# Five matmul operands moved to new byte offsets from the weight ring

## The diff under test

Five distances from the weight ring change, all else staying where it was relative to its base. `X` begins 64 instead of 32 bytes past a multiple of 512. `REG` moves up by 160 bytes, so `hid` begins at 256 past instead of 96, and with it everything placed from `REG`. `T0` is moved 96 bytes further than `REG`, so `merged` begins at 352 past; `T1` another 64, so `attn_x` begins at 416 past; `hgrn_x` another 32, at 448 past. `x_res` and `y` move with `T0`. Every engine's instructions, their order and their waits are the same as before; only their source lines are one less, since one line of the placement is gone.

```diff
-        cursor[0] += 32
+        cursor[0] += 64
         X = place("X", [P, DT, 2 * S], R32)
-        cursor[0] += 32
         mx, mx1, negm, den, es = [place(n, [P, 2, 4]) for n in ("mx", "mx1", "negm", "den", "es")]
         lbc = place("lbc", [P, 6, HGH])
-        REG = (cursor[0] + 63) // 64 * 64 + 32
+        REG = (cursor[0] + 63) // 64 * 64 + 192
...
-        T0 = REG + NP1 * KB
-        T1 = T0 + 31 * KB
+        T0 = REG + NP1 * KB + 96
+        T1 = T0 + 31 * KB + 64
         attn_x = place("attn_x", [P, 8, 2 * S], R32, at=T1)
-        hgrn_x = place("hgrn_x", [P, 8, 2 * S], R32, at=T1 + 16 * KB)
+        hgrn_x = place("hgrn_x", [P, 8, 2 * S], R32, at=T1 + 16 * KB + 32)
...
-        x_res = place("x_res", [P, DT, S], at=REG + 90 * KB)
-        y = place("y", [P, DT, S], at=REG + 74 * KB)
+        x_res = place("x_res", [P, DT, S], at=REG + 90 * KB + 96)
+        y = place("y", [P, DT, S], at=REG + 74 * KB + 96)
         hid = place("hid", [P, 24, 2 * S], R32, at=REG)
```

## The program it belongs to

```python
# first block
h = rmsnorm(x, g_pre_mix) * (1 + scale1) + shift1
proj = h @ w_in                       # 2048 x 9472: q, k, v, the recurrence's q, f, i, g, two gates
y_a = sliding_window_attention(...) @ w_attn_proj
y_h = (rmsnorm(hgrn2_recurrence(...)) * sigmoid(g_h)) @ w_hgrn_proj
y = (sigmoid(gate_a) * y_a + sigmoid(gate_h) * y_h) @ w_out
x = x + gate1 * rmsnorm(y, g_post_mix)
g_ffn, u_ffn = split(h2 @ w_ffn_in)   # 2048 x 11264
x = x + gate2 * rmsnorm((silu(g_ffn) * u_ffn) @ w_ffn_out, g_post_ffn)
# second block: the same skeleton with block attention, a windowed pool and a convolved FFN
x = x + concat(a, m) @ w_out_2
x = x + conv_ffn(rms_norm(x, ffn_norm_g_2), w_up, conv_w, conv_b, w_down)
```

## The kernel as it stood

| | |
|---|---|
| median of 3 runs | 2672.72 us (2672.32 to 2673.97) |
| the profiled execution | 2670.3 us, of which the span from first to last instruction is 2668.2 us |
| TensorE matmul rows busy | 2550.4 us, 96% of the span, 14954 matmuls |
| VectorE busy | 1833.6 us, 69% |
| ScalarE busy | 1312.6 us, 49% |
| mean granted TensorE clock | 0.978 of full speed |
| HBM read | 547.14 MB, a mean of 206 GB/s with the 2.11 MB written |

### Its profile

How to read it: one execution, slowest core, us unless ns; L and a number is a source line. 1 busy time by engine, 2 the same in 40 slices (tenths; PEclk the granted TensorE clock), 3 DMA queues, 4 the chain that set the end, 5 groups by cost and what they waited for, 6 DMA issues and landing times.

```text
span 2668.2 us, 41905 instructions
## 1 busy us (share of the span) xinstructions
PE 2550.4 (96%) x14954; PEld 2233.3 (84%) x14954; DVE 1833.6 (69%) x2249; ACT 1312.6 (49%) x1693; POOL 31.1 (1%) x36
## 2 busy tenths in 40 slices
PE   4899989999997999999999989999999999999997
PEld 4888868888786888888888867888888888888886
DVE  6789997777787555676555565566677774477764
ACT  1345556566444444434444454545555554455542
POOL 0000000000000000000000000030000000000000
PEclk9699999999998999999999989999999999999999
DMA  9898974555683666798666546544555556555564
GB/s 377 306 337 305 320 266 142 165 154 158 205 293 114 189 189 189 245 304 263 189 189 190 186 137 182 174 150 150 174 176 188 190 189 197 187 175 188 190 202 134
DMA packets 491943, 550.69 MB, mean 206 GB/s; under 512 B 18776, under 2 KB 448864, under 8 KB 491840
## 3 DMA queue, kind: packets, MB, share of 16 engines
q1 hardware_dynamic: 489840, 542.10, 63.0%
q0 software_dynamic: 2000, 7.22, 0.9%
HBM read 547.14 MB, written 2.11 MB: 206 GB/s over the span
## 4 chain that ended last, share of the span: by engine, by line
PE 80%; DVE 9%; issue 5%; ACT 3%; DMA 1%; SPq 1%; DVEq 0%; ACTq 0%; POOL 0%
PE psg L1841 75%; PE pss L1841 5%; DVE w_lo L1174 2%; DVE gate_acc_mix L1155 2%; ACT w_hi L664 1%; DVE first_acc L1252 1%; SPq L528 1%; DMA stage<-in_w_ada 1%; DVE proj L1138 0%; DVE Pq L1389 0%; ACT X L745 0%; DVE decay L1378 0%; DVE decay L1391 0%; DVE decay L1377 0%; DMA raw<-in_w_in 0%
## 5 line engine op out<-in xcount | busy, mean ns | idle before, releaser
L1841 PE MATMUL psg<-X,w_hi 128*128 128x512 f32 x4512 | 1581.6, 395 | 21.3 <-issue 14.7
L1174 DVE TENSOR_TENSOR w_lo<-raw,w_hi 128x1024 fp32r<-128x1024 f32 x832 | 1007.8, 1229 | 633.6 <-ACT w_hi L664 625.5
L664 ACT ACTIVATE w_hi<-raw 128x1024 fp32r<-128x1024 f32 x832 | 867.0, 1057 | 834.0 <-PE psg L1841 785.0
L1841 PE MATMUL psg<-X,w_lo 128*128 128x256 f32 x4512 | 1251.0, 282 | 0.0
L1841 PEld LDWEIGHTS psg<-X,w_hi 128*128 128x128 f32 x4512 | 844.4, 189 | 198.7 <-issue 20.1
L1841 PEld LDWEIGHTS psg<-X,w_lo 128*128 128x128 f32 x4512 | 856.3, 190 | 12.2 <-issue 1.4
L1841 PE MATMUL psg<-hid,w_hi 128*128 128x512 f32 x1664 | 581.4, 394 | 0.2 <-issue 0.2
L1841 PE MATMUL psg<-hid,w_lo 128*128 128x256 f32 x1664 | 458.1, 279 | 0.0
L1841 PEld LDWEIGHTS psg<-hid,w_hi 128*128 128x128 f32 x1664 | 309.5, 187 | 71.6 <-issue 0.6
L1841 PEld LDWEIGHTS psg<-hid,w_lo 128*128 128x128 f32 x1664 | 312.0, 188 | 3.6
L649 ACT ACTIVATE half<-psg 128x512 f32<-128x512 f32 x205 | 119.0, 580 | 10.3 <-PE psg L1841 10.1
(11 more groups left out here) (302 smaller groups left out, 1545.7 us busy)
## 6 DMA issues: line engine op xcount, KB each, us to landing
raw<-in_w_in SPq DMA_DIRECT2D x212, 512.0 KB, 4.5
raw<-in_w_ffn_in SPq DMA_DIRECT2D x176, 512.0 KB, 3.9
raw<-in_w_up SPq DMA_DIRECT2D x176, 512.0 KB, 5.0
raw<-in_w_ffn_out SPq DMA_DIRECT2D x88, 512.0 KB, 4.6
raw<-in_w_down SPq DMA_DIRECT2D x88, 512.0 KB, 3.4
gate_w_mix<-in_w_ada SPq DMA_DIRECT2D x160, 256.0 KB, 5.3
stage<-in_w_ada SPq DMA_DIRECT2D x64, 512.0 KB, 10.3
raw<-in_w_out SPq DMA_DIRECT2D x64, 512.0 KB, 4.5
```

Source lines behind the costliest of these rows:

```text
L664: nc.scalar.activation(w_hi[:, half_slot(j, p), :, :], raw[:, slot_of(j, p), :, :], ACT.Copy).then_inc(hi_ready, 1)
L1174: nc.vector.tensor_tensor(w_lo[:, hs, :, :], raw[:, slot_of(j, p), :, :], w_hi[:, hs, :, :].bitcast(F32), ALU.subtract).then_inc(raw_used, 1)
L1841: return nc.tensor.matmul(out_, l, r_, start=start, stop=stop)
```

## Expected

The prediction took TensorE's big matmuls into `psg` to bound the kernel; +7.0 us for `X` and 0 for everything else, on the median of 2672.7 us, gave 2680 us, with 2640 to 2712 us to hold 8 in 10.

## Timing with the edit

Run time stayed within half a per cent, up by 0.29%.

The changed kernel takes 2679.86 us (median of 9 runs, 2678.61 to 2682.28), the kernel before 2672.32 us in the 9 runs beside them (2671.40 to 2673.97). The ratio is 1.0029, with a 95% interval of 1.0019 to 1.0040: slower by 7.5 us. The profiled execution took 2679.43 us, 9.1 more than that of before.

The account below looks back on a forecast made before the run.

Parts of the forecast that it names:

- The bound: Whole kernel: TensorE's big matmuls into `psg` bound it, so nearly every nanosecond on a pair appears in the total.
- `X`'s term: Matmul pairs on `X`, 32 to 64 bytes: 1.55 ns more on each of 4512 pairs, +7.0 us.
- main step: Pairs on `X`: at 64 they cost midway between the known 347.5 ns at 32 and 350.6 at 96, 349.05.
- The other four tiles' 0: Pairs on `hid`, `merged`, `attn_x`, `hgrn_x`, together 2176: they keep 350.6 ns at their new distances, 0 us.
- The forecast's own condition: All tiles: `X` pairs between 348.5 and 350 ns, the rest within 1 ns of before; 2676 to 2686 us, 31%.
- nothing else moved: VectorE's products and loads into gate slots: no price for their new addresses, 0 us; half-clock pairs stay at 640 ns.
- Nothing changes: All pairs: the 3.1 ns between `X` and `hid` belong to something other than distance; 2672.7 us, chance 14%.
- The cost climbs: All five tiles: 3.1 ns more per 64 bytes of distance, +27.3 us, 2700 us, chance 14%.
- Multiples of 64 are bad: Pairs on `X`, `hid`, `hgrn_x`: colliding more at multiples of 64, +73 us, 2745 us, chance 9%.
- Faster: Pairs on `X`: cost may dip at 64, a quarter of the excess gone gives 2648 us, all 2573; chance 32%.

Follow-up runs that it names:

- experiment 5: Against the kernel before: `w_lo` 64 bytes later, all five tiles 64 past from `w_hi` and 0 from `w_lo`; 2640.6 us, ratio 0.9881.
- Experiment 7: Against the changed kernel: `X` put back to 32 past, the other four tiles left as changed; 2673.98 us, ratio 1.0006 (0.9997 to 1.0015).
- experiment 1: Against the kernel before: all five tiles placed 32 bytes past a multiple of 512 from the weight ring; 2666.53 us, ratio 0.9980.
- experiment 2: Against the kernel before: `X` placed at 96 and the four other tiles at 160; 2678.2 us.
- experiment 3: Against the changed kernel: weight ring moved up 32 bytes, tiles' addresses kept, so distances are 32, 224, 320, 384 and 416; 2672.25 us.
- experiment 4: Against the kernel before: `w_lo` moved 64 bytes away from `w_hi`, `X` at 160 from `w_hi` and 96 from `w_lo`; 2689.31 us.
- experiment 6: Six kernels against the kernel before: `w_lo` moved by 32, 96, 128, 160, 192 or 224 bytes, `X` at 0 from it; 2658.95 to 2687.62 us.

## Afterwards

### Why the prediction was right

**The bound** held in most of the long jobs from up1a on, and not everywhere. The prediction took a busy TensorE in 120 to 330 us (205.68 of 210 us) as a sign that a pair's time appears in the total there too. The chain that ended last in that stretch, by line, first of the kernel before, then of the changed one, says otherwise:

```profile
by line: issue 28.9%; PE psg L1841 18.9%; DVE gate_acc_mix L1155 15.6%; DVE w_lo L1174 6.6%; ACT w_hi L664 3.9%; DMA raw<-in_w_in 2.7%; DVE proj L1138 2.6%; ACT probs L884 1.9%; DVE probs L1473 1.7%; DVE mx L1464 1.6%; ACT probs L882 1.6%; 
```

```profile
by line: PE psg L1840 45.3%; issue 14.2%; DVE gate_acc_mix L1154 8.4%; PE pss L1840 3.2%; DMA raw<-in_w_in 3.1%; ACT w_hi L663 2.9%; PE pss L2036 2.5%; DVE w_lo L1173 2.3%; PE pss L2046 2.1%; ACT probs L883 1.9%; DVE probs L1472 1.8%; ACT p
```

The big matmuls held 18.9% of it before and 45.3% after, 55 us more in this stretch alone, which is half of the rise from 80% to 84%. Behind it up1a and up1b grew by 1.6 and 1.5 us, what their windows give for 768 and 640 pairs, while up2a, whose window gives 1.9 us (768 x 2.5 ns), grew by 0.5 only. In experiment 5 the time taken from the pairs stopped appearing in up2a and up2b, where another chain then ended last.

**`X`'s term** (+7.0 us) had the right sign and place, and as a sum nearly the size: the windows rose by 1.9 ns in up1a and 2.5 in up2a where 1.55 was taken, the jobs on `X` grew by 9.5 us, and the median by 7.5. Up1a's window counts 1433 matmuls where about 1435 were forecast. Experiment 7 shows that this term carries the change, but for 1.9 us that are within noise. But the way to it, a straight line from 32 to 96, was not sound. At equal distances from both halves the steady pair is 346.7 at 32, 348.9 or 353.3 at 64, 350.0 at 96, 351.1 at 384, 346.7 at 160 and 353.3 at 448: no line runs through these. The prediction called its main step wrong if `X` at 64 did not lie between its neighbours; its means do, but a fifth of its stretches, at 353, lie outside. That the total came out is in part luck, since two errors offset. The distances that count as steady, 2615 of the 4512, grew by 3.2 ns each, twice the 1.55 taken, 8.4 us together. The other 1897, at the starts and ends of groups and in waits, grew by 1.8 us, of which 1.6 in hg. `attn_x`, whose pairs lie within m1, gave 0.7 back, which leaves the 9.5.

**The other four tiles' 0** came true as a sum and not tile by tile: `hid` alternates around its old price, `attn_x` gained 3.1 ns and `hgrn_x` lost 3.4 on 128 pairs each, 0.4 us, and `merged` did not move. The forecast's own condition, every other tile within 1 ns of before, was not met by these two. Experiment 7 measures the sum at 1.9 us with an interval that includes no change. That nothing else moved (VectorE's products, the pairs at half clock, the instructions) was as forecast.

**The rivals.** *Nothing changes* falls with experiments 1, 2 and 5. The rule of the Trainium skill that was set beside it (TensorE: Matmul & The Clock Gate, section "Step-by-step: what each phase is for") says that loading the next weights takes no read bandwidth from the running matmul. As it was taken there, that the distance cannot matter, the measurements decide against it: moved offsets alone took the kernel from 2673.1 to 2640.6 us. Whether it is the reads themselves that meet, no run shows. *The cost climbs* falls in the changed kernel itself: `merged`, 256 bytes further, has the pair that it had, and `hgrn_x` 353.3 ns where the climb gives about 367. *Multiples of 64 are bad* falls in the changed kernel, where `X` rose by 3.2 ns and not by 11, and again with experiment 5, where all tiles lie at multiples of 64 from both halves and the pair is the shortest seen. *Faster* was wrong for `X` at 64 with both halves of the ring at one distance; its idea, that there are distances with a much smaller excess, is right: 340.0 ns is 6.7 less than at 32. It takes `w_lo` to be moved as well, which this change does not do.

**What is shown and what is not.** Shown: the distances of the streamed tile from both halves of the weight ring set the pair (experiments 1 to 7), the address of the streamed tile does not (experiment 3), and the pattern does not repeat after 128 bytes. A repeat after 256 fits what was seen (`merged` 350.0 at 96 and 350.1 at 352; 346.7 at 160 and at 416; 348.9 and 353.3 for `X` at 64 and for `merged` at 320 in experiment 3) but rests on these three places. That it is two reads of one memory in each other's way, as the prediction read it, fits but remains an inference: no row counts such collisions. Why a stretch at some distances takes one of two rhythms stays open. That what comes before its start has a part in it is shown (rhythms change at interruptions); what about the start picks one is not.

### What to carry to other kernels

Where weight loads run beside full-rate matmuls on the path, the byte distance between the streamed tile and the weight blocks is a number to tune: it cost no instruction here and was worth up to 0.6% to the worse (experiment 4, one run) and 1.2% to the better. It is not to be interpolated from two points; one run with every operand at another distance measures several, if it is read from start to start within a group and group by group, since means over groups hide rhythms. And the gain ends where the next chain ends last, so the stage should be looked at again after it.

### What was unexpected of the hardware

- One stream with a fixed distance, fixed shapes and a granted clock of 1.00 has two lasting rhythms: `hid` at 256 bytes runs whole groups at 353.3 or at 346.7 ns, often the one after the other, and a break of 1.2 us within a group can change it.
- With the streamed tile 64 bytes from `w_hi`, the position of `w_lo` moves a pair between 340.0 ns (at 0 from the tile) and 348.9 or 353.3 (at 64). The 768 columns take 320 at 2.4 GHz, so over all places the excess goes from 20 to some 33 ns. At 1.2 GHz, with `X` at 32 and at 64, it is gone: 640 ns for 768 columns.
